# Threshold search of a sparse attention: the second block's test and move go from VectorE to GpSimd

### What does this kernel compute?

```python
def dsa_select_attend(q, qi, wi, k, v, ki, q_pos, k_pos, topk, rel_bias):
    causal = k_pos[None, :] <= q_pos[:, None]
    idx = jnp.einsum('thd,sd->ths', qi.astype(F32), ki.astype(F32))
    score = jnp.einsum('th,ths->ts', wi.astype(F32), jax.nn.relu(idx))
    score = jnp.where(causal, score, -jnp.inf)
    _, sel = lax.top_k(score, topk)          # topk = 256
    ...
    p = jax.nn.softmax(logits, axis=-1)
    o = jnp.einsum('tgrk,tkgd->tgrd', p, vs)
```

### What was edited?

VectorE's `flag` and `move` are gone. GpSimd's `bisect` takes an index for the block and does test and move of both blocks in every slot: in the pairs 1 to 3 VectorE's block first, in the pairs 4 to 7 ScalarE's first. The event between the test and the move on VectorE is gone too. Results are the same numbers.

```diff
-    def bisect(n, it):
-        b = PAIRS[n][0]
+    def bisect(n, it, i):
+        b = PAIRS[n][i]
         s, N = slot_of(b), 128 * (b + 1)
-        g.wait_ge(*E.c_cnt[0](n, it))
-        g.tensor_scalar(out=k.b_st[:, s:s + 1], in0=k.b_cnt[:, s:s + 1], scalar1=N - 510.5, scalar2=k.b_wh[:, s, it:it + 1],
-                        op0=ALU.is_le, op1=ALU.mult).then_inc(*ch.up())
+        limit, test = ((N - 510.5, ALU.is_le), (255.5, ALU.is_ge))[i]
+        g.wait_ge(*E.c_cnt[i](n, it))
+        g.tensor_scalar(out=k.b_st[:, s:s + 1], in0=k.b_cnt[:, s:s + 1], scalar1=limit, scalar2=k.b_wh[:, s, it:it + 1],
+                        op0=test, op1=ALU.mult).then_inc(*ch.up())
         g.wait_ge(*ch.now())
         back = it + 1 if it + 1 < NBIS else it
         g.tensor_scalar(out=k.b_mid[:, s:s + 1], in0=k.b_st[:, s:s + 1], scalar1=k.b_mid[:, s:s + 1], scalar2=k.b_wh[:, s, back:back + 1],
-                        op0=ALU.add, op1=ALU.subtract).then_inc(*E.c_mid[0].up(n, it))
+                        op0=ALU.add, op1=ALU.subtract).then_inc(*E.c_mid[i].up(n, it))
...
     for n, it in SLOTS:
         gs = gslot(n, it)
-        bisect(n, it)
+        for i in (1, 0) if n < 4 else (0, 1):
+            bisect(n, it, i)
...
         for u in part(score_units(n + 1), it - 1, SCORE_SLOTS):
             accumulate(u)
-        flag(n, it)
         if it >= 20 and n + 1 < NPH:
             (range_lo if it % 2 == 0 else range_mx)(PAIRS[n + 1][(it - 20) // 2])
         for b in seq_at(gs, IDX_AT):
             index_low(b)
         norms(l_slot(n, it))
-        move(n, it)
```

More of the change, by code:

```diff
@@ L1123, in count @@
                         op0=ALU.is_ge, op1=ALU.add, accum_out=k.b_cnt[:, s:s + 1]).then_inc(*E.c_cnt[1].up(n, it))
[L1125 to L1136, removed]
     def s_count(it):
@@ L2330, in attention_events @@
     E.c_mid = [Event(nc, "c_mid%d" % i, steps) for i in range(2)]
-    E.c_flag = Event(nc, "c_flag", steps)
     E.m_b = Event(nc, "m_b", [b for pr in PAIRS for b in pr[::-1]])
```

### What did one profiled run look like?

One profiled execution on the slowest core, in us unless ns is written; L12 is line 12 of the kernel. 1 busy time (PEld: TensorE's weight loads), 2 busy tenths in 40 slices (PEclk: granted clock), 3 DMA queues, 4 the chain that ended last, 5 costly groups with the idle time before them and its releaser, 6 DMA issues.

```text
span 2820.0 us, 47529 instructions; the slowest of 8 cores (2799.7 to 2820.0 us)
## 1 busy us (share of the span) xinstructions
PE 2333.5 (83%) x14780; PEld 1163.6 (41%) x14780; DVE 1767.6 (63%) x3151; ACT 1214.5 (43%) x1856; POOL 612.9 (22%) x1045
## 2 busy tenths in 40 slices
PE   5884533667677799999999798897988978999999
PEld 3442311434445444444444343343433434444444
DVE  2555889887776543566558566565665754566557
ACT  2554877878777625211223333343343435311120
POOL 2652344332333300000001122222232320000000
PEclk9996655778889899999999899999999998999999
DMA  7212220433344391111312136437355363111203
GB/s 137 83 42 68 83 45 2 73 60 63 61 76 82 56 207 28 31 31 31 60 31 52 46 120 140 116 112 157 112 135 128 112 141 62 31 31 31 45 1 124
DMA packets 114898, 214.64 MB, mean 76 GB/s; under 512 B 8832, under 2 KB 47232, under 8 KB 114656
## 3 DMA queue, kind: packets, MB, share of 16 engines
q0 software_dynamic: 57536, 98.36, 21.0%
q1 hardware_dynamic: 57120, 113.23, 12.7%
HBM read 252.37 MB, written 49.17 MB: 107 GB/s over the span
## 4 chain that ended last, share of the span: by engine, by line
PE 63%; DVE 13%; issue 10%; ACT 6%; POOL 4%; DMA 3%; POOLq 1%; DVEq 1%; ACTq 0%; SPq 0%
PE psall L1408 16%; PE psall L1435 16%; PE psall L1740 7%; PE psall L1726 4%; PE psall L1829 3%; PE psall L1321 2%; PE psall L723 2%; PE psall L746 1%; PE psall L724 1%; ACT junk L949 1%; POOL rs L267 1%; ACT pT L910 1%; DVE junk L1122 1%; DMA stb<-st_in 1%; DVE stb L2029 1%
## 5 line engine op out<-in xcount | busy, mean ns | idle before, releaser
L1435 PE MATMUL psall<-W,U 128*128 128x512 bf16 (+1 forms) x2176 | 476.2, 379 | 0.0
L1408 PE MATMUL psall<-HQ,W 128*128 128x512 bf16 (+1 forms) x2560 | 462.3, 343 | 0.2 <-ACT R L1461 0.2
L1517 DVE SCALAR_TENSOR_TENSOR x<-psall,nrs,x 128x512 f32<-128x512 f32 (+1 forms) x544 | 404.9, 749 | 58.2 <-PE psall L1435 3.9
L1461 ACT ACTIVATE R<-psall 128x512 bf16<-128x512 f32 (+1 forms) x320 | 160.9, 521 | 619.8 <-PE psall L1408 618.5
L1496 DVE TENSOR_TENSOR U<-R 128x512 bf16<-128x512 bf16 (+1 forms) x320 | 116.0, 377 | 344.4 <-ACT R L1461 344.4
L1408 PEld LDWEIGHTS psall<-HQ,W 128*128 128x128 bf16 x2560 | 216.6, 98 | 248.1 <-issue 8.3
L1435 PEld LDWEIGHTS psall<-W,U 128*128 128x128 bf16 (+1 forms) x2176 | 211.5, 99 | 252.3 <-issue 7.2
L1122 DVE TENSOR_SCALAR_CACHE_REDUCE junk<-acc,b_mid 128x640 bf16<-128x640 f32 (+6 forms) x168 | 237.2, 1412 | 27.2 <-POOL b_mid L994 7.7
L949 ACT ACTIVATE junk<-acc,b_mid 128x768 bf16<-128x768 f32 (+6 forms) x168 | 228.8, 1362 | 36.3 <-POOL b_mid L1004 22.7
L746 PE MATMUL psall<-Vall,pT 128*128 128x129 bf16 x1088 | 98.7, 240 | 77.0 <-ACT pT L910 55.3
L910 ACT ACTIVATE pT<-psall 128x1024 bf16<-128x1024 f32 (+1 forms) x144 | 139.3, 972 | 47.0 <-PE psall L724 28.0
(11 more groups left out here) (279 smaller groups left out, 3751.6 us busy)
## 6 DMA issues: line engine op xcount, KB each, us to landing
stb<-st_in SPq DMA_DIRECT2D x64, 512.0 KB, 4.7
r_s<-stb SPq DMA_DIRECT2D x64, 512.0 KB, 3.1
W<-w_mlp_in POOLq DMA_DIRECT2D x16, 1024.0 KB, 13.9
W<-w_mlp_out POOLq DMA_DIRECT2D x16, 1024.0 KB, 9.7
xs<-x_p SPq DMA_DIRECT2D x16, 512.0 KB, 4.5
x<-x_p SPq DMA_DIRECT2D x16, 512.0 KB, 8.6
RT<-rot SPq DMA_DIRECT2D x16, 512.0 KB, 6.0
y_p<-x SPq DMA_DIRECT2D x16, 512.0 KB, 2.7
```

The lines of the kernel that those rows point to most:

```text
L1408: last = pe.matmul(k.ps[u % 4][:, 0:n], lhsT=k.W1[w1_slot(l, fg)][:, kc, ffc * 128:(ffc + 1) * 128], rhs=k.HQ[:, kc, t0:t0 + n], start=(kc ...
L1435: last = pe.matmul(k.ps[4 + u % 4][0:n, :], lhsT=k.U[fg % 2][:, j, cols(c)], rhs=k.W2[fg % 3][:, j, half * 512:(half + 1) * 512], start=(j ...
L1461: act.activation(out=k.R[u % 2][:, 0:n], in_=k.ps[u % 4][:, 0:n], func=AF.Relu).then_inc(*E.u_r.up(l, fg, ffc, ti))
L1517: v.scalar_tensor_tensor(out=half_of(k, c, half), in0=k.ps[4 + u % 4][0:n, :], scalar=k.nrs[0:n, c:c + 1], in1=half_of(k, c, half), op0=AL ...
```

### What were the times without the change?

| | |
|---|---|
| median of 3 runs | 2829.28 us (2821.59 to 3105.91) |
| profiled execution, its span on the slowest core | 2820.0 us |
| busy over the span | TensorE 83%, VectorE 63%, ScalarE 43%, GpSimd 22% |
| search slots, first to last count on VectorE | 261.8 to 977.9 us |
| VectorE's counts (L1122) | 168, 1412 ns mean; idle before them 27.2 us |
| ScalarE's counts (L949) | 168, 1362 ns mean; idle before them 36.3 us, of which for `b_mid` L1004 22.7 us |
| GpSimd's tests (L1000) | 168, 318 ns mean |

### Faster or slower?

The edit cost 0.91% of the run time.

The kernel takes 2843.84 us (median of 5 runs, 2839.31 to 3103.28) against 2829.28 us before: the ratio is 1.0091, interval 1.0049 to 1.0132, so it is slower by a little under one per cent. The profiled execution has a span of 2838.3 us. Single executions of both kernels lie near 3100 us, where the TensorE clock of one die is lower; the ratio leaves them out, so it is not the quotient of the two medians. In 16 executions taken beside the first four experiments the kernel before had a median of 2820.66 us, and in 13 beside the last two 2822.19 us; against these the kernel after is 22 to 23 us longer, not 15.

What follows compares the result with a forecast made beforehand. The prediction took no engine alone to bound the 168 search slots, the chain passing between engines. Its terms gave 2829 - 30 + 10 = 2809, rounded down to 2807 us, with a range of 2775 to 2835.

Steps and rivals of the forecast that it cites:

- It acts in the slots, and no engine alone bounds them: In the 168 search slots, about 262 to 980 us, the chain passes between engines; slots are some 4.3 us each.
- The gain of 30 us: In the search slots, removing VectorE's test and move gains about a quarter of at most 119 us.
- The trip over GpSimd: In some 15 slots without other VectorE work, about half a microsecond longer each, giving back 7 us; hidden in most.
- The shared queue: In the search slots, one in-order queue ties ScalarE's and VectorE's searches to each other's counts; 3 us allowed.
- The prediction's own way to a slower end: In most slots the engine ahead stands for the late one, 0.3 us in 168 slots; about 2850 us, no separate chance.
- What is gained in the slots reaches the end in full: Behind the search slots, later stages wait for the attention, so the whole slot gain was to shorten the kernel.

Runs made afterwards that it cites:

- the first four experiments: Changed kernel with gather ahead, 2835.76 us; with VectorE's block first, 2842.13; kernel before with a copied GpSimd queue, 2865.06; change in pairs 2 to 5 alone, 2815.99.
- the last two: Kernel before without ScalarE's test and move in pairs 6 and 7, 2812.48 us; the same with GpSimd doing VectorE's there, 2811.09 us.

### Why was the prediction wrong?

The prediction was a gain of about 22 us, from 2829 to 2807 us; measured were 2843.84 us and a ratio of 1.0091 (1.0049 to 1.0132).

**The main cause.** GpSimd takes its work in order, and the change put both blocks' searches and the gathers into that one queue. In pairs 1 to 3, with VectorE's block first in line, ScalarE's test and the gathers stand behind VectorE's count: ScalarE's test starts 1.52, 1.23 and 0.77 us after its count, where it was 0.37, 0.52 and 0.25. In pairs 4 to 7, with ScalarE's first, VectorE's test stands 1.0 to 1.5 us behind its own count. With a copy of that queue added to the kernel before, in which VectorE kept its own test and move, the search slots grew from 715.4 to 757.9 us (mean of the cores) and the kernel by 1.6% (1.0140 to 1.0180). The change itself has 738.3. So the queue costs up to 42 us, and relieving VectorE wins back up to 20. Both are upper values, as the copy also waited for its own second instruction, by which GpSimd idled 31.4 us on the slowest core; the net loss of 22.9 us does not hang on it.

- **"It acts in the slots, and no engine alone bounds them": right but for pair 2.** VectorE was busy 84.6 us of 100 in a heavy stretch, ScalarE 84.2. With VectorE 72 us less busy over the span, TensorE's work per 100 us stood still (67.3 and 67.6). In pair 2 VectorE came near to bounding the slots, busy 110.9 of 121 us between 367 and 488 us.
- **The gain of 30 us, a quarter of the 119 us that VectorE's two instructions and their gaps take in 168 slots: not the step that turned the sign.** Against the kernel with the copied queue the change saves 26.1 us in pairs 1 to 6, 9.6 of them in pair 2, and loses 6.6 in pair 7, where VectorE now waits for GpSimd: 19.6 us in all, an upper value as said. Against the kernel before only pair 2 gained clearly, 110.8 to 102.5 us, and it did so too when the change was made in pairs 2 to 5 alone (102.7). In pairs 3 to 5 the change is -0.3, +1.5 and +2.2 us.
- **The trip over GpSimd, 7 us in some 15 slots without other VectorE work: small, but met in more slots.** The trip is 1.14 us. With ScalarE's search taken out of the queue in pairs 6 and 7, moving VectorE's test and move to GpSimd lengthened these pairs by -0.1 and 2.3 us, though VectorE then idled ahead of 33 of their 48 counts: most of that idle time cost nothing.
- **The shared queue, 3 us, since the two engines "run near each other": the step that failed.** It cost up to 42 us. The engines do not run near each other: before the change ScalarE's count ended 1.7 us ahead of VectorE's in pair 2, and VectorE's 2.0 and 1.9 us ahead of ScalarE's in pairs 6 and 7 (mean over slots and cores). Tied to it, VectorE idled 42.8 and 36.8 us just before its counts in these pairs (5.2 and 3.4 before), and they took 92.1 and 60.8 us instead of 85.6 and 51.9. Leaving the change out of pairs 1, 6 and 7 brought all three back (123.8, 85.8, 51.8 us) and the kernel to 2815.99 us, ratio 0.9987 (0.9977 to 0.9997).
- **The work that GpSimd has in hand when ScalarE's count is done: missing from the sum.** In the kernel with the copied queue GpSimd stood only 6.4 us in all for VectorE's counts in pairs 4 to 7, and these pairs grew by 21.8 us all the same. In pair 6 ScalarE's test started 0.70 us after its count instead of 0.38 (0.56 in the change), and the pair took 94.1 us with VectorE's own middle. So VectorE's wait explains most of pair 7, which came back to 54.2 us in that kernel, but is not shown to be what lengthens pair 6.
- **The prediction's own way to a slower end, the queue at 0.3 us in each of 168 slots less the 30 us gained: nearest to what happened.** That makes 20 us more, 2850 us; measured were 22.9 us more in the slots. It was given too small a chance.
- **The gathers behind the tests: missing from the sum.** In 14 of pair 1's 24 slots GpSimd issues a gather of index keys, 4.1 to 4.8 us from issue to landing, and ScalarE needs it in the next slot of 5.2 us. It went out behind two tests, two moves and the later of the two counts; ScalarE's wait for it rose from 9.2 to 21.3 us (on the slowest core of each kernel) and pair 1 from 123.9 to 136.5 us. With the gather ahead of the tests the pair took 126.9 us and the kernel 1.0051 (1.0031 to 1.0071) of the time before.
- **"What is gained in the slots reaches the end in full": nearly, and for losses too.** The slots lost 22.9 us and the mean span grew by 17.6 us; the part behind the last count was 5.4 us shorter, for a reason that no run shows.

One thing goes with the loss and was not held apart. TensorE's mean granted clock, as a share of full speed, fell from 0.90 to 0.86 in pair 6 and from 0.86 to 0.82 in pair 7 (mean of the cores), and TensorE was busy 3.1 and 4.2 us longer in them. How much of the 6.5 and 8.9 us comes by way of the clock is open.

Which of the two blocks is first in line is not the cause: with VectorE's first in every pair the kernel took 1.0091 (1.0058 to 1.0124) of the time before, the same as the change. Pair 6 was 4.3 us shorter, pair 5 2.8 us longer, pair 7 unmoved. Nor did more work on GpSimd slow VectorE's counts, which took 1412 ns before and 1409 after. The Trainium skill, Perfetto Trace Analysis, "Optimizing Scalar/DVE Operations", warns that GpSimd and VectorE share an SBUF read port, so that moving work between them may not help; here the move did not help either, but the counts' length shows that the port is not why.

The Trainium skill, TensorE: Matmul & The Clock Gate, "Architectural detail", calls the queues of ScalarE and VectorE strictly first in, first out, and GpSimd's so for each of its cores. The trace agrees: at 951.5 us, in pair 7, VectorE had its count ready, and it stood 5.28 us until ScalarE's count, test and move and then its own had gone by.

### What carries over to other kernels?

Before giving an idle engine a short job, list what stands behind the job in its queue and how late the job's input can be. The price is the wait ahead of the job, and also the job itself where it makes another engine's test late. An in-order helper that serves two producers ties them to each other, and the producer that is usually ahead loses its lead; compare when their results come, pair by pair, before pricing the tie. Long-latency issues such as gathers belong ahead of such waits. Relief showed as a clear gain only where the relieved engine was close to full: pair 2, 110.9 of 121 us busy. In pair 3, where VectorE was also the fullest engine but busy 103.7 of 123 us, the change gained 0.3 us.

### What did the runs show of the hardware that was not expected?

A gather of 512 KB (128 rows of 1024 f32) took 4.1 to 4.8 us from issue to landing, with 1.04 us of GpSimd for the issue, so moving that issue inside a slot of 5.2 us moves the slot's end. A count handed to GpSimd comes back to VectorE 1.14 us after VectorE's last work, of which the two instructions are 0.30 and 0.38 us; the rest, 0.46 us, is in the hand-overs. The Trainium skill, DMA: Bandwidth & Descriptors, "Anatomy of one DMA", gives 2.0 us plus the bytes at 436 GB/s; that makes 3.2 us for this gather, an estimate from that page, and the trace has 4.3 us as its median.
